# Stick-breaking attention: a scan operand moved from PSUM to SBUF, and three PSUM banks in place of two for turned probabilities

## What was changed

`unread` becomes a tile of one element per partition in SBUF, and the PSUM bank that it held becomes a third `turned` bank (NTB 3). The number of turns that PE issues ahead of the value matmuls of the same step was tied to NTB; it stays 2, under a name of its own (AHEAD).

```diff
--- before.py
+++ after.py
@@ -1163,7 +1163,7 @@
     def sem(name):
         return nc.alloc_semaphore(f"st_{name}")
 
-    NS, NTB, R, TURN_LAG, USE_LAG = 4, 2, 4, 3, 4
+    NS, NTB, R, TURN_LAG, USE_LAG, AHEAD = 4, 3, 4, 3, 4, 2
     FULL, TAIL_AT = NT - 1, 3
     NG = PAIRS * FULL
     NU = NG + 1
@@ -1224,7 +1224,7 @@
     banks = [ctx.enter_context(nc.psum_tensor(f"st_banks{b}", [P, 512], F32)) for b in range(NS)]
     turned = [ctx.enter_context(nc.psum_tensor(f"st_turned{b}", [P, 4, P], F32)) for b in range(NTB)]
     o = ctx.enter_context(nc.psum_tensor("st_o", [P, 4 * P], F32))
-    unread = ctx.enter_context(nc.psum_tensor("st_unread", [P, 1], F32))
+    unread = sb("unread", [P, 1])
     unread_set = sem("unread_set")
     mask_made, mask_stored = sem("mask_made"), sem("mask_stored")
     v_in = [sem(f"v_in{b}") for b in range(2)]
@@ -1385,11 +1385,11 @@
                 for k, chunks_beside in woven(n):
                     if k is not None:
                         score(n, k)
-                    for c in chunks_beside[:NTB]:
+                    for c in chunks_beside[:AHEAD]:
                         turn(c)
                     if not k and USE_LAG <= n < NG + USE_LAG:
                         use(n - USE_LAG)
-                    for c in chunks_beside[NTB:]:
+                    for c in chunks_beside[AHEAD:]:
                         turn(c)
                 if n < NG:
                     i, t = divmod(n, FULL)
```

## What the kernel has to compute

```python
def stick_breaking_attend(q, q_pos, k, v, k_pos):
    z = jnp.einsum('bqhd,blhd->bhql', q, k).astype(jnp.float32) * (HEAD_DIM ** -0.5)
    strict = (k_pos[None, :] < q_pos[:, None])[None, None]
    log_keep = jnp.where(strict, jax.nn.log_sigmoid(-z), 0.0)
    after = lax.cumsum(log_keep, axis=3, reverse=True) - log_keep
    log_a = jnp.where(strict, jax.nn.log_sigmoid(z) + after, -jnp.inf)
    return jnp.einsum('bhql,blhd->bqhd', jnp.exp(log_a).astype(v.dtype), v)
```

## The kernel as it stood

| what | value |
|---|---|
| time, median of 3 runs | 2263.69 us (2263.19 to 2265.13) |
| the profiled execution's own time | 2265.39 us |
| its span | 2263.7 us |
| mean granted TensorE clock | 0.975 of full speed |
| PE busy over the span | 2110.9 us (93%) |
| DVE busy | 1376.6 us (61%) |
| ACT busy | 739.8 us (33%) |
| POOL busy | 152.4 us (7%) |
| the stick-breaking stage | about 700 to 866 us of the span |

### One profiled run, no edit

How to read it: one execution, slowest core, us unless ns; L and a number is a source line. 1 busy time by engine, 2 the same in 40 slices (tenths; PEclk the granted TensorE clock), 3 DMA queues, 4 the chain that set the end, 5 groups by cost and what they waited for, 6 DMA issues and landing times. The chain is left out here.

```text
span 2263.7 us, 36155 instructions
## 1 busy us (share of the span) xinstructions
PE 2110.9 (93%) x13267; PEld 1762.9 (78%) x13267; DVE 1376.6 (61%) x2404; ACT 739.8 (33%) x1347; POOL 152.4 (7%) x214
## 2 busy tenths in 40 slices
PE   6888999999998988998887989899999999999997
PEld 6735888888886766566656878899999999999996
DVE  5478787665595784764445543356575666656565
ACT  4164111111115895673334332221221212122213
POOL 0000000000003550001440000000000000000000
PEclk9899999999999999999998999999999999999998
DMA  4411222232223203735996340210111111010102
GB/s 162 131 41 59 89 83 89 86 120 83 86 71 85 80 12 78 228 121 206 385 393 222 137 149 1 60 57 28 56 37 47 54 30 56 28 56 28 56 19 88
DMA packets 183026, 220.32 MB, mean 97 GB/s; under 512 B 30028, under 2 KB 122828, under 8 KB 181756
## 3 DMA queue, kind: packets, MB, share of 16 engines
q1 hardware_dynamic: 168228, 189.11, 25.7%
q0 software_dynamic: 8320, 27.27, 3.1%
q10 hardware_dynamic: 6360, 2.38, 0.4%
HBM read 182.35 MB, written 36.13 MB: 97 GB/s over the span
## 5 line engine op out<-in xcount | busy, mean ns | idle before, releaser
L2942 DVE TENSOR_TENSOR x_all<-x_all,ff_down 128x512 f32<-128x512 f32 x360 | 245.1, 688 | 148.5 <-PE ff_down L2813 148.5
L558 PE MATMUL pr_acc<-pr_w_hi,h_hi 128*128 128x512 f32 x720 | 283.0, 393 | 8.0 <-PEq L838 8.0
L559 PE MATMUL pr_acc<-pr_w_lo,h_hi 128*128 128x512 f32 x720 | 282.9, 393 | 0.0
L560 PE MATMUL pr_acc<-pr_w_hi,h_lo 128*128 128x512 f32 x720 | 282.7, 393 | 0.0
L990 DVE TENSOR_SCALAR_CACHE_REDUCE bi_flags<-scores,bi_thr 128x384 bf16<-128x384 f32 (+6 forms) x231 | 215.9, 992 | 1.2
L2798 PE MATMUL ff_up<-m_hi,up_hi 128*128 128x368 f32 x528 | 175.5, 332 | 2.0 <-PEq L2584 2.0
L480 ACT ACTIVATE pr_staged<-pr_acc 128x512 f32<-128x512 f32 x72 | 43.2, 599 | 404.7 <-PE pr_acc L560 404.7
L2800 PE MATMUL ff_up<-m_hi,up_lo 128*128 128x368 f32 x528 | 174.8, 331 | 0.0
L2799 PE MATMUL ff_up<-m_lo,up_hi 128*128 128x368 f32 x528 | 174.7, 331 | 0.0
L2799 PE MATMUL ff_up<-m_lo,ff_up_hi 128*128 128x368 f32 x528 | 174.2, 330 | 0.0
L2798 PE MATMUL ff_up<-m_hi,ff_up_hi 128*128 128x368 f32 x528 | 173.6, 329 | 0.0
(11 more groups left out here) (360 smaller groups left out, 4245.9 us busy)
## 6 DMA issues: line engine op xcount, KB each, us to landing
out_proj<-pr_staged SPq DMA_DIRECT2D x90, 256.0 KB, 2.0
up_raw<-in_w_up SPq DMA_DIRECT2D x44, 512.0 KB, 5.0
w_raw<-in_w_in SPq DMA_DIRECT2D x10, 2048.0 KB, 8.3
sa_keys<-in_cache_k_a SPq DMA_DIRECT2D x64, 256.0 KB, 7.2
sa_keys<-in_cache_k_b SPq DMA_DIRECT2D x64, 256.0 KB, 8.5
sa_values<-in_cache_v_b POOLq DMA_DIRECT2D x56, 256.0 KB, 8.5
sa_values<-in_cache_v_a POOLq DMA_DIRECT2D x48, 256.0 KB, 7.5
ff_down_raw<-in_w_down SPq DMA_DIRECT2D x22, 512.0 KB, 3.5
```

Source lines behind the costliest of these rows:

```text
L558: pe.matmul(out, hi[:, c, at], w_hi[s][:, c, 0:width], start=c == 0, stop=False)
L559: pe.matmul(out, hi[:, c, at], w_lo[s][:, c, 0:width], start=False, stop=False)
L560: ins = pe.matmul(out, lo[:, c, at], w_hi[s][:, c, 0:width], start=False, stop=c == KC - 1)
L2942: dve.tensor_tensor(at, at, down[n][:], ALU.add).then_inc(down_added.sem, 1)
```

## Expected

PE and ACT were fullest in the stage before; after, DVE and POOL taking turns were to bound it. +38 us serial time, about +5 for starts without scores, -4 for PE: +39, so 2302 us, range 2284 to 2317.

## Timing with the edit

Change in run time: +1.0%.

| | before | after |
|---|---|---|
| time, median | 2263.44 us (2262.70 to 2265.13, 4 runs) | 2286.69 us (2285.61 to 2288.98, 4 runs) |
| the profiled execution, its span | 2265.39 us, 2263.7 us | 2286.17 us, 2284.5 us |
| the stage, first transpose to last value matmul | 701.9 to 866.4: 164.5 us | 699.8 to 887.7: 187.9 us |
| mean granted TensorE clock | 0.975 | 0.971 |

The change makes the kernel slower: ratio 1.0103, 95% interval [1.0085, 1.0120], or +23.3 us. The two profiled executions differ by 20.8 us: the stage grew by 23.4 us, it began 2.1 us earlier (a difference that was there before the stage), and what lies behind it is 0.5 us shorter. So the whole loss lies in the stage.

What follows compares the result with a forecast made beforehand.

Steps and rivals of the forecast that it cites:

- That scan and product take turns: Stick-breaking stage: with the scan's second operand in SBUF, DVE's scans and POOL's products exclude each other; part of +38 us.
- That this sets the end of the stage: DVE and POOL, one after the other, need 185 us where they have about 147, lengthening the stage; PE waits for POOL.
- the serial time: DVE's 116.8 and POOL's 81.4 us in the stage, less waits already held: 185 us one after the other, +38.
- The 13 us taken off: Waits for POOL already inside DVE's busy time: 8 x 1.1 us for casts and 4 x 1.1 for the subtraction.
- about 5 were forecast: In the stage, about +5 us for starts at which DVE finds no scores ready.
- forecast: -4: At the stage's end, -4 us because PE has less left over.
- The third bank: Turning matmuls wait less for ACT's copy (5.3 us in all): 1 to 3 us alone, no gain beside the exclusion.
- The strongest case against: Scan reads its repeated element without holding what POOL needs; overlap stays, bank brings 2 us: 2261.5 us; faster had 0.12.

## Review

### Why the prediction was right in direction and mechanism, and where its size was off

**The main cause.** The kernel got 23.3 us slower because the second operand of DVE's scan (the running product over a row), one element that the operation never uses, moved from PSUM to SBUF. Since then that scan and POOL's product of the same rows run one after the other, where they ran side by side. Three measurements carry it: with the element in SBUF and nothing else changed the kernel took 2287.67 us against 2264.43 for the kernel before, run beside it (1.0104 [1.0087, 1.0121]), as much as the full change; with POOL's products cut to one column (the weighting of the other columns is left out) the place of the element made no difference (2263.71 us in SBUF, 2263.69 in PSUM); and a one-column product took 0.20 us beside scans with the element in PSUM but up to 2.12 us, nearly a whole scan, beside scans with it in SBUF.

**That scan and product take turns: right.** It was argued from casts of k (DVE's copies of the next keys into another number format) in the kernel before, all in SBUF, that averaged 1.52 us against 0.41 for casts of q of the same size, and one of which ended just after POOL did. A cast has one input, so these rows showed that some DVE work and the products exclude each other, not that a scan would join in; nearer to it was the subtraction of k with two inputs in SBUF, 1.55 us in the mean against 0.29 with the products cut to one column. After the change a scan of 1040 columns lasts 4.05 us where it lasted 2.29, and DVE's and POOL's instructions end alternately. In the page "SBUF — State Buffer" of the Trainium skill, section "Who interferes with whom", a DVE instruction with two SBUF inputs is said to contend with a GpSimd instruction that reads SBUF, and one with at most one SBUF input, outside certain modes, is not; the traces agree for this scan on both counts (products of 1023 columns 3.20 us against 2.01).

**That this sets the end of the stage: right.** The chain of DVE and POOL became longer than what PE and ACT need: from DVE's first cast to POOL's last product one of the two was busy in 167.3 of 174.5 us, where it had been 130.9 of 147.6, and PE's waits for POOL before it transposes the products went from 1.4 to 15.8 us. With the products cut to one column, but the element still in PSUM, the kernel was no faster than before (0.9997 [0.9988, 1.0007]): before the change the two engines had slack, and the loss is only the part of their serial time that exceeds it.

**The size: 39 us forecast, 23.3 measured. The term that failed is the serial time.** The measured 2286.69 us lies near the lower end of the range of 2284 to 2317. The 185 us that both engines need one after the other were added up from full durations, as if nothing overlapped. The 13 us taken off for waits that DVE's casts and subtraction already held were right: with POOL's products cut to one column DVE was busy 103.7 us in the stage instead of 116.8. In the trace after, the time in which at least one of them is busy is 169.0 us over the whole stage, 167.3 of them from DVE's first cast on. The 16 us between 185 and 169 are overlap: at a change of hands the next instruction ends earlier than its own full duration after the other engine's, a scan of 896 columns 1.89 us after a product where it lasts 2.0 alone, a product of 895 columns 1.56 us after a scan where it lasts 1.78 alone. The trace has 58 products that begin while DVE is busy and end after it, with 0.12 to 0.21 us hidden in each, and 53 scans and casts the other way, with 0.09 to 0.13 us each: 17 us added up, within about 1 us of what was missing. What is hidden does not grow with the width. Whether the engines truly overlap there, or the profile records an instruction longer than it holds the other up, no run here tells. The page "SBUF — State Buffer" of the Trainium skill, section "SBUF: two separate sides", has the shared ports held for the whole instruction; by the recorded ends in this trace, which decide here, it is the instruction but for 0.1 us of a scan and 0.2 us of a product.

The rest of the sum, from the trace: from the stage's first transpose to POOL's last product it took 149.4 us before (701.9 to 851.3) and 176.2 after (699.8 to 876.0), +26.8. Of the 176.2, 167.3 are DVE or POOL busy, 7.1 are gaps in which neither is (about 5 were forecast, for starts at which DVE finds no scores ready), and 1.8 lie ahead of DVE's first cast. From POOL's last product to the last value matmul it took 15.1 us before and 11.7 after, -3.4 (forecast: -4, since PE has less left over at the end). 26.8 - 3.4 is the 23.4 us that the stage grew.

**The third bank: right in both parts.** A worth of 1 to 3 us alone was forecast, and nothing beside the exclusion. With POOL's products cut to one column and the element in SBUF it was worth 2.4 us by the medians (ratio to the kernel before 0.9989 [0.9979, 0.9998] with it, 0.9998 [0.9988, 1.0007] without, so at the edge of what the runs resolve); with full products, 2286.69 us with it and 2287.67 without, nothing that can be measured. PE's wait for ACT to empty a bank shrank in both (6.7 to 3.1 us, 5.7 to 3.0 us); with full products PE waits 15.8 us for POOL with either number of banks.

**The strongest case against: that a scan reads its repeated single element without holding POOL up.** It did not happen. The scan asks nothing new of SBUF but one element, repeated, which its operation ignores, and it still excludes the product.

**A smaller part not forecast.** The last 144 value matmuls of the stage took 5.4 us before at a granted clock of 0.93 of full speed and 7.0 us after at 0.66; with the element in SBUF and two banks, 6.0 us at 0.82. That is 1.6 us of the 23.4; its cause was not tested.

### What to carry to other kernels

When DVE and POOL work side by side in SBUF, look at where each DVE operand lies: a dummy operand in PSUM let scan and product overlap and saved 23 us here, though it occupied a whole bank. Look for the exclusion before changing anything: a cast or subtraction that is several times longer in one place than in another, and ends with a POOL instruction, is a sign of it. Price it as the time both engines need one after the other, less the time that they have before they hold up the stage. Take the cost of an instruction from the distance between alternating ends, not from its full duration.

### What the runs showed of the hardware that had not been expected

Exclusion is not quite for an instruction's full recorded duration: about 0.1 us of a scan and 0.2 us of a product overlap with the other engine in the record, which over this stage made 16 to 17 us. It also falls on tiny instructions: a one-column product (0.19 us alone) took up to 2.12 us beside a scan and ended with it. And taking 66 of POOL's 81 us out of the stage, with the waits of casts and of PE for it, changed the kernel's time by nothing measurable.
